# Moving a quad's scatter into the next quad's block of transposes and gathers (two-layer decoder trunk, one core)

### What does this kernel compute?

```
def moe(h, router_w, router_bias, w_gate, w_up, w_down):
    ...
    for e in range(N_EXPERTS):
        he = jax.nn.silu(t @ w_gate[e]) * (t @ w_up[e])
        y = y + gates[:, e:e + 1] * (he @ w_down[e])
    ...
x = layer_norm(ALPHA * x + ff, p['ln2_w'][layer], p['ln2_b'][layer])
```

### What was edited?

`scatter(q)` no longer follows `down(q, 1)`. Its six pieces are done in quad q + 1, in a new function `turns`, between the transposes and the gathers, in banks 6, 7, 0, 1, 0, 1. DVE's `add_back` goes with them. The last quad's scatter stays at the end. The matmul of means moves from between `gate_up(3, 0)` and `gate_up(3, 1)` to behind `down(3, 0)`, and DVE's `sum_ahead` into quad 3, ahead of `centred_copies`. ACT's second transposed copy comes before its second gather copy. No instruction of arithmetic is added or dropped.

```
-        BACK_BANKS = ((0, 1, 2, 3, 6, 7), (2, 3, 6, 4, 2, 3))
+        BACK_BANKS = ((6, 7, 0, 1, 0, 1), (2, 3, 6, 4, 2, 3))
...
+                def scatter(q, pieces):
+                    for n in pieces:
+                        b, j = divmod(n, 3)
+                        c0, c1 = SCATTER[j]
+                        y_ready(q, b, j)
+                        if q + 1 < QUADS:
+                            if n < 2:
+                                pe.wait_ge(sem("moe_hidden"), 2 * (L0 + q + 1) + n + 1)
+                            elif n < 4:
+                                pe.wait_ge(sem("hT_copied"), 2 * (L0 + q + 1) + n - 1)
+                            else:
+                                pe.wait_ge(sem("moe_added"), added_back(layer, q, n - 2))
...
+                def turns(q):
+                    turn_hidden(q, 0)
+                    for i in range(4):
+                        if q:
+                            scatter(q - 1, [i])
+                        if i == 1:
+                            turn_hidden(q, 1)
+                        if q + 1 < QUADS:
+                            gather(q + 1, [i])
+                    if q:
+                        scatter(q - 1, [4, 5])
...
                     gate_up(q, 0)
...
-                    if q + 1 == QUADS:
-                        pe.wait_ge(sem("norm_ahead"), 4 * layer + 2)
-                        pe.matmul(mean_bank(2 * layer + 1)[:, 0:T], mean_ones[:, :], late_sums[:, 0, :],
-                                  start=True, stop=True).then_inc(sem("norm_sum"), 1)
                     gate_up(q, 1)
-                    turn_hidden(q, 0)
-                    if q + 1 < QUADS:
-                        gather(q + 1)
-                    turn_hidden(q, 1)
+                    turns(q)
                     down(q, 0)
                     if q + 1 < QUADS:
                         down(q, 1)
                     else:
+                        pe.wait_ge(sem("norm_ahead"), 4 * layer + 2)
+                        pe.matmul(mean_bank(2 * layer + 1)[:, 0:T], mean_ones[:, :], late_sums[:, 0, :],
+                                  start=True, stop=True).then_inc(sem("norm_sum"), 1)
                         down_last()
-                    scatter(q)
+                scatter(QUADS - 1, range(6))
...
                 for q in range(QUADS):
                     hidden(q)
+                    for i in range(4):
+                        if q:
+                            add_back(q - 1, [i])
+                        if q + 1 < QUADS and i % 2:
+                            gathered(dve, affine, i, L0 + q + 1)
+                    if q + 2 < QUADS:
+                        one_hot(SEL[:, :, :, :], q + 2).then_inc(sem("moe_slots"), 1)
+                    if q:
+                        add_back(q - 1, [4, 5])
...
                     else:
+                        sum_ahead()
                         centred_copies()
-                    add_back(q)
-                    if q + 2 == QUADS:
-                        sum_ahead()
+                add_back(QUADS - 1, range(6))
```

More of the change, by code:

```diff
@@ L1294, in experts, with gather @@
                 L0 = QUADS * layer
-                def gather(q):
-                    for i in range(4):
+                def gather(q, parts):
+                    for i in parts:
                         if q >= 1 and i == 0:
@@ L1302, in gather @@
                             pe.wait_ge(sem("pt_copied"), 3 * (layer + 1))
-                        if q >= 2 and i == 2:
-                            pe.wait_ge(sem("moe_added"), 12 * (L0 + q - 1))
+                        if q >= 2 and i < 2:
+                            y_ready(q - 2, i, 1)
                         for c in range(2):
@@ L1324, in gate_up @@
                                     pe.wait_ge(sem("moe_slots"), SLOT_MARKS * layer + 2)
-                                if q >= 1 and half == 0:
-                                    pe.wait_ge(sem("moe_added"), added_back(layer, q - 1, 4 + b if i else b))
+                                if q >= 1 and i == 1 and half == 0:
+                                    y_ready(q - 1, b, 0)
+                                if q >= 2 and i == 0 and half == 0:
+                                    pe.wait_ge(sem("moe_added"), added_back(layer, q - 2, 4 + b))
                                 for c in range(c0, c0 + 4 // parts):
@@ L1350, in down @@
                             pe.wait_ge(sem("hT_copied"), 2 * (L0 + q) + b + 1)
+                            if q >= 1:
+                                pe.wait_ge(sem("moe_added"), added_back(layer, q - 1, b))
                         else:
@@ L1366, in down_last @@
                         for b in range(2):
+                            if j:
+                                pe.wait_ge(sem("moe_added"), added_back(layer, q - 1, 4 + b))
                             for f in range(4):
@@ L1384, in y_ready @@
                         pe.wait_ge(sem("y_copied_late"), 2 * layer + part)
[L1386 to L1399, removed]
+                def scatter(q, pieces):
[10 more added lines that the diff above has]
+                                pe.wait_ge(sem("moe_added"), added_back(layer, q, n - 2))
+                        elif n >= 4:
+                            pe.wait_ge(sem("moe_added"), added_back(layer, q, n - 4))
+                        for c in range(c0, c1):
+                            mm = pe.matmul(back_bank(q, n)[:, (c - c0) * SPREAD_N:(c - c0 + 1) * SPREAD_N],
+                                           Y[:, b, c * P:(c + 1) * P], PT[:, 2 * q + b, :], start=True, stop=True)
+                        mm.then_inc(sem("moe_back"), 1)
@@ L1412, in experts @@
                 pe.wait_ge(sem("xtm_copied"), 4 * (layer + 1))
-                gather(0)
+                gather(0, range(4))
                 pe.wait_ge(sem("decode_inputs"), 2 * layer + 2)
@@ L2572, in out_read, with add_back @@
                         dve.wait_ge(sem("block_done"), block_mark(layer, q, 2 + n))
-                def add_back(q):
-                    if q == 0:
+                def add_back(q, pieces):
+                    if q == pieces[0] == 0:
                         dve.wait_ge(sem("moe_residual"), layer + 1)
[L2577 to L2586, removed]
+                    for at in pieces:
+                        b, j = divmod(at, 3)
+                        c0, c1 = SCATTER[j]
+                        n = 6 * (L0 + q) + at
+                        dve.wait_ge(sem("moe_back"), n + 1)
+                        if n >= 3:
+                            dve.wait_ge(sem("moe_added"), 2 * (n - 2))
+                        back = back_bank(q, at)[:, 0:(c1 - c0) * SPREAD_N].rearrange("p (c t) -> p c t", t=SPREAD_N)
+                        for part, of in ((slice(P * b, P * (b + 1)), slice(0, P)), (slice(NP, T), slice(P, SPREAD_N))):
+                            dve.tensor_tensor(xacc[:, c0:c1, part], xacc[:, c0:c1, part], back[:, :, of], ALU.add).then_inc(
+                                sem("moe_added"), 1)
                 flag = dve.value_load(over[0:1, 0:1], min_val=0, max_val=1)
```

9 lines of the change are left out of this document (3 added, 6 removed).

### What did one profiled run look like?

The page is one execution under the profiler, slowest core; times in us unless marked ns, Lnnn a source line. Parts: engine busy times, 40 slices in busy tenths (PEclk is TensorE's granted clock), DMA queues, the critical chain, the costliest instruction groups (busy, mean ns, idle before and its releaser), DMA issues.

```text
span 918.0 us, 15656 instructions
## 1 busy us (share of the span) xinstructions
PE 889.0 (97%) x6519; PEld 556.3 (61%) x6519; DVE 371.9 (41%) x971; ACT 278.4 (30%) x595; POOL 102.7 (11%) x164
## 2 busy tenths in 40 slices
PE   8999999999999999999999999999999999999985
PEld 6878777777887344444425787777875343434424
DVE  1368877976214311121313336676337030201314
ACT  3534543332104220101002248888305120101003
POOL 2132040653000000000000101111400000000000
PEclk9999999999999999999999999999999999999998
DMA  9964254868998799999995864347699999999991
GB/s 367 353 270 149 102 197 175 325 234 354 432 431 335 303 383 429 425 428 427 426 424 242 365 277 155 133 153 260 237 428 426 426 407 427 426 428 426 427 398 52
DMA packets 26332, 299.77 MB, mean 327 GB/s; under 512 B 3400, under 2 KB 4936, under 8 KB 7048
## 3 DMA queue, kind: packets, MB, share of 16 engines
q1 hardware_dynamic: 21024, 268.51, 70.7%
q0 software_dynamic: 4544, 29.65, 8.8%
q10 hardware_dynamic: 688, 0.53, 0.2%
HBM read 283.26 MB, written 15.53 MB: 325 GB/s over the span
## 4 chain that ended last, share of the span: by engine, by line
PE 82%; DMA 9%; DVE 5%; ACT 2%; issue 1%; SPq 0%; POOL 0%; DVEq 0%; ACTq 0%; POOLq 0%
PE bank L1331 18%; PE bank L951 14%; PE bank L1355 11%; PE bank L1527 8%; PE bank L1198 6%; PE bank L1514 5%; DMA ring<-in_w_down 4%; DMA A<-in_w_down 4%; PE bank L1308 3%; PE bank L1219 3%; PE bank L1397 2%; PE bank L1369 2%; DMA ring<-in_w_ab 1%; PE bank L1010 1%; PE bank L1024 1%; PE bank L1043 1%
## 5 line engine op out<-in xcount | busy, mean ns | idle before, releaser
L1331 PE MATMUL bank<-ring,W 128*32 128x512 f32 x1280 | 174.2, 593 | 0.8 <-DMA ring<-in_w_up 0.8
L951 PE MATMUL bank<-xT,ring 128*128 128x264 f32 x704 | 161.9, 388 | 1.4 <-DMA ring<-in_w_ab 1.4
L951 PEld LDWEIGHTS bank<-xT,ring 128*128 128x128 f32 x704 | 131.9, 190 | 28.4 <-issue 4.7
L1331 PEld LDWEIGHTS bank<-ring,W 128*32 128x32 f32 x1280 | 48.9, 110 | 99.2 <-issue 96.9
L1331 PE MATMUL bank<-A,W 128*32 128x512 f32 x512 | 98.5, 593 | 0.9 <-DMA ring<-in_w_up 0.9
L2522 DVE TENSOR_TENSOR gkg<-gkg,bank 128x512 f32<-128x512 f32 x16 | 11.0, 688 | 169.1 <-PE bank L1331 169.1
L1527 PE MATMUL bank<-xT,ring 128*128 128x264 f32 x320 | 76.1, 389 | 0.0
L1527 PEld LDWEIGHTS bank<-xT,ring 128*128 128x128 f32 x320 | 58.9, 190 | 10.2 <-issue 0.2
L1355 PE MATMUL bank<-A,W 128*32 128x512 f32 x352 | 63.1, 593 | 0.0
L1198 PE MATMUL bank<-A,ring 128*128 128x264 f32 x256 | 57.4, 386 | 0.3 <-ACT A L1609 0.3
L1355 PE MATMUL bank<-ring,W 128*32 128x512 f32 x416 | 56.3, 593 | 1.2 <-DMA ring<-in_w_down 1.2
(11 more groups left out here) (346 smaller groups left out, 1239.2 us busy)
## 6 DMA issues: line engine op xcount, KB each, us to landing
ring<-in_w_gate SPq DMA_DIRECT2D x21, 2048.0 KB, 18.4
ring<-in_w_up SPq DMA_DIRECT2D x18, 2048.0 KB, 19.7
ring<-in_w_down SPq DMA_DIRECT2D x13, 2048.0 KB, 21.6
ring<-in_w_ab SPq DMA_DIRECT2D x10, 2048.0 KB, 8.2
A<-in_w_down SPq DMA_DIRECT2D x10, 2048.0 KB, 17.0
A<-in_w_up SPq DMA_DIRECT2D x10, 2048.0 KB, 24.2
ring<-in_w_c SPq DMA_DIRECT2D x8, 2048.0 KB, 11.0
A<-in_w_gate SPq DMA_DIRECT2D x5, 2048.0 KB, 18.3
```

The lines of the kernel that those rows point to most:

```text
L951: mm = pe.matmul(ab_bank(m)[:, 0:T], slot(AB_IN0 + m // 4, 8)[:, c, (m % 4) * P:(m % 4 + 1) * P], xT[:, c, :], start=(c == 0), stop=(c == ...
L1331: mm = pe.matmul(out[ROWS * g:ROWS * (g + 1), :], xg[:, c, E_G * b + g, :], w[g][:, c % 4 // 2, c % 2, :], start=(c == 0), stop=(c == DC - 1))
```

### What were the times without the change?

| | us |
|---|---|
| median of 3 runs (919.11 to 920.07) | 920.0 |
| the profiled execution | 919.69 |
| its span, first to last instruction | 918.0 |
| PE busy | 889.0 |
| DVE busy | 371.9 |
| ACT busy | 278.4 |

### What was expected?

Weight landings, fixed against the layer's start, were taken to bound quad 3. Terms of 2.1 + 0.4 to 0.5 + 0.44, taken as 2.9 us a layer, gave +5.8 us on the 920.0 median: 925.8 us, range 922.5 to 930.0.

### Did it help?

New time over old: 1.0093, so slower.

The changed kernel took 928.34 us (median of 4 executions, 926.38 to 930.75), the kernel before 919.8 us. The ratio is 1.0093, 95% interval 1.0078 to 1.0108: slower by 8.5 us. A later set on another occasion gave 927.39 us (6 executions) and 1.0090 (1.0075 to 1.0105). The forecast was 925.8 us with a range of 922.5 to 930.0.

What follows compares the result with a forecast made beforehand.

Steps and rivals of the forecast that it cites:

- Step 1: Scatter removed from between the quads, 3.90 us a quad: the time becomes waiting for quad 3's up weights; gain nothing.
- Step 2: Scatter added between up(3, 1) and down(3, 0): 4.93 us of work where 2.80 stood, down(3, 0) late by 2.1 us.
- Step 3: New waits for copies and adds in the block before down(3, 0): 0.5 us taken, ends 0 and 1.5 us.
- Step 4: Matmul of means behind down(3, 0), past the last binding wait: cost 0.44 us a layer, ends 0.2 and 0.5.
- Step 5: DVE's sums, subtraction and queued reductions in quad 3: it catches up with 0.3 us left; cost 0, up to 0.5.
- Landings that follow the freed homes: Quad 3's weights in home whenever PE asks: -2.1 us a layer, 915.7 us in all; chance 0.07.
- The faster queue: Quad 3's landings come 2.9 us sooner, so loss and gain cancel: 920.0 us; chance 0.07.
- The clock: TensorE's clock drops from 2.4 to 1.2 GHz in up(3, 1): 932.7 to 939.6 us; chance 0.06.
- the granted clock stays 1.00: Sign of a right forecast: PE's clock does not fall behind quad 3's new waits of 2.6 and 2.9 us.

Runs made afterwards that it cites:

- The scatter moved within quad 3: Changed kernel with quad 2's scatter ahead of the two waits for up weights and the matmul of means between the transposes: 919.39 us, 0.9997.
- the short loads: Both kernels with three quarters of quad 3's gate weights left unloaded: kernel before 914.78 us, changed kernel 914.01 us.
- the split gather: Kernel before with gather 2 and 3 of quad 0 put behind down(0, 0) and gather 1 behind the second transposes: 916.62 us, 0.9974.
- the repeated run: The changed kernel measured once more, unaltered, in a later set: 927.39 us, 1.0090 against the kernel before.
- the changed one with the split gather: Changed kernel with quad 0's gather 2 and 3 put behind down(0, 0): 925.07 us, 1.0055 against the kernel before.

### Why was the prediction right, point by point?

**What bounds the kernel.** Right. It was called a landing at a fixed time (fixed to about a microsecond, as it turned out: where quad 0 is untouched and PE waits for it, up(3, 1) of layer 0 starts between 472.39 and 473.72 us in seven traces), with PE's 97% a busy engine but not a late one. The scatter moved within quad 3 (no cost), the short loads (no loss) and the split gather (landing and time move together) each show it. The signs named for it came: up(3, 1) and down(3, 0) stand 12.65 us apart at full clock (12.4 forecast), and the chain enters DMA at up(3, 1).

**Step 1, the scatter removed, gains nothing.** Right in kind. The times freed became waits. Their size was 3.84 and 2.26 us ahead of up(3, 0) where 2.6 was forecast, and in the repeated run 3.44 and, with 0.54 ahead of the second gate group, 3.25. One reason is a small gain that I had not counted: a woven quad takes PE 49.64 us and not 50.0. The chain of the changed kernel, layer 0, has consecutive gate and up steps at

```profile
347.06 27.47 PE bank L1333 x256
...
396.70 27.47 PE bank L1333 x256
```

so after two woven quads PE reached up(3, 0) a further 0.8 us ahead, and waited that much longer. The wait ahead of up(3, 1) is the distance of two landings less the 7.07 us of work between: 2.73 us in layer 0 of the repeated run, 3.60 in layer 1 of the first, where the two landings lay 10.68 us apart (881.59 - 870.91) and not 9.80.

**Step 2, the scatter between up(3, 1) and down(3, 0).** Right, and the bulk of the loss: the block is 5.58 us long, 5.4 forecast, so 2.8 us a layer in place of 2.6.

**Step 3, the new waits.** Right: PE waits for ACT's second copy (0.3 us idle in either layer), and hardly for DVE's adds. The block exceeds its bare 4.93 us by 0.65; I had taken 0.5. Of it 0.30 is idle; the other 0.35 lies between matmuls of different lines and I have not traced it.

**Step 4, the means.** Mis-sized. The 0.44 us of the forecast is the duration of one of the two instructions, or twice the 0.22 us between their starts, and neither is what the step takes. Behind down(3, 0) it holds 0.64 us in the chain, the two down groups come to 14.09 us and not 14.02, 0.7 in all. The kernel before had the size already: its means start at 868.59 and the next group at 869.23. The run with this part alone gives 0.6 to 0.7 a layer.

**Step 5, DVE catches up.** Right, with a little more cover than forecast. Timeline of DVE in the changed kernel, layer 0:

```profile
494.06 2.35 DVE L2563 TENSOR_TENSOR W<-W,bank 128x2112 f32<-128x2112 f32 x1 [4.64 <-PE bank L1451]
496.45 1.29 DVE L2571 TENSOR_REDUCE W<-bank 128x1 f32<-128x512 f32 x2
497.65 0.75 DVE L2574 TENSOR_REDUCE W<-bank 128x1 f32<-128x256 f32 x2
...
499.40 0.42 DVE L2580 TENSOR_REDUCE W<-bank 128x1 f32<-128x256 f32 x1 [0.74 <-PE bank L1375]
```

The reduction at 499.40 still waits 0.74 us for PE, so DVE was 0.74 us early, not 0.3; it is the same in layer 1.

**The rivals.** Landings that follow the freed homes: wrong; in the changed kernel up(3, 1) of layer 0 lands at 473.72 and 473.37 in two executions, 473.27 before, although its gate and up steps run 4 us earlier. The faster queue: wrong for the same reason. The clock was given 0.06, and the sign "the granted clock stays 1.00" failed. What failed is the step from one window, in which the clock had held through 2.6 us of idle time, to "a wait of 2.9 us should therefore pass". One case shows that it can hold, not that it will: it fell behind 2.15, 2.39, 2.71, 2.72, 3.60 and 3.84 us and held behind 2.26, 2.69, 2.73 and 3.44. The price named there was 6.9 us a layer for a group worked wholly at half speed and half of that for half a group; the worst group lost 2.8 us. That rival was therefore partly true at the same time as the forecast, and the spread of 926.4 to 930.8 us goes with the mean clock. The forecast loss was 5.8 us, the measured one 8.5 us in the first set and 8.0 in the second. Of the 2.7 and 2.2 us between, 1.3 are in the terms of the sum (7.1 against 5.8: the block with its waits and the means); the other 1.4 and 0.9 fit the clock and late landings, in parts that the runs do not give. The mechanism alone puts the time inside the range; that clock and landings added no more to the median is in part luck, for one execution of the four, 930.75 us, lies outside.

By the advice of the Trainium skill ("TensorE: Matmul & The Clock Gate", "Why this matters for your kernels") idle gaps between bursts of matmuls are to be avoided; here the traces agree in part: 9.88 us for a group of 7.07 behind a gap of 3.60, but 7.07 behind one of 3.44.

### What carries over to other kernels?

Where an engine is 97% busy but the last groups start at the pace of the loads, work placed ahead of such a start is free as long as it fits into the wait, and work placed behind it is paid for, less what wait is left there; the same 3.90 us scatter cost nothing ahead of the up groups and 2.8 us behind them. Small waits (0.8 and 1.2 us) whose groups start at the distance that one group's loads take (9.8 us) are the sign, more than their size. The gain lies where the queue runs dry, here 140 us earlier, and not where the engine waits: closing 1.8 us of it gave 2.9 us in two layers. And a new wait of 2 to 4 us on PE is a risk to its clock that one trace does not price; look at several executions.

### What did the runs show of the hardware?

- The granted clock fell to half (1.2 GHz) behind single waits of PE of 3.84, 3.60 and 2.71 us in the changed kernel, 2.72 us in the changed one with the split gather, and 2.39 and 2.15 us in the one with the means moved alone; the group behind took 8.8 to 9.9 us and not 7.07. It held (2.4 GHz) behind 3.44, 2.73 and 2.26 us in the changed kernel and 2.69 us with the split gather. No length of wait separates the two lists. The same program on the same inputs lost between 0 and 2.8 us a layer of its time in this way.
- A 128x264 matmul of the full array (128*128) whose two instructions start 0.22 us apart takes 0.64 us of PE's chain when it stands between groups of 128*32 matmuls, and the next group is 7.09 us and not 6.95 us long. Between two sets of transposes, which are 128*128 as well, it takes 0.46 us (884.28 to 884.74 in the kernel with the scatter where PE waits).
- The landing of one and the same group moved by 0.35 us between two executions of the changed kernel (473.72 and 473.37).
